# Three weight tiles of a decoder step are prepared earlier: a load in front of the memory wait, a high part in front of the gates' tanh, low parts in front of key tiles and gate rows

## The chip, the cores and the metric

The kernel runs on one core of a Trainium2 chip. Its time is the device time of one execution in microseconds (us); the profile's span runs from the first to the last instruction of the core and is a little shorter. Engines are called by their names or by the profile's: TensorE (PE, its weight loads PEld), VectorE (DVE), ScalarE (ACT), GpSimd (POOL) and SyncE (SP), whose queue issues most of the loads.

## The reference

One inference step of a one-layer decoder trunk, for a prompt of 256 tokens and 8 samples of 8 tokens (320 tokens in all, width 2048). In f32:

```python
def prompt_layer(x, mem, norm_g, w_in, ...):
    (q_nsa, cmp_kv, sel_kv, win_kv, g_nsa, z_nsa, q_moba, moba_kv, z_moba,
     q_mem, z_mem, g_merge) = in_projection(x, norm_g, w_in)       # rmsnorm(x) @ w_in
...
    kc, vc, kc_end = compress_tokens(cmp_kv, phi_pos, phi_w1, phi_w2)
    o_nsa = nsa_prompt(...)                                         # compressed, selected and window attention
    o_moba = moba_prompt(...)
    mem_kv = (rmsnorm(mem, mem_norm_g) @ w_mem_kv).reshape(b, mem.shape[1], 2, MEM_HEADS, HEAD_DIM)
    o_mem = cross_attend(...)
    y = merge_branches(...)                                         # gates * (branches @ w_br) @ w_out
```

The samples do the same with caches of 256 past tokens. `compress_tokens` puts each block of 32 rows (the samples' own and those gathered from the cache by a page table, 2 pages of 128 rows for each of 8 sequences) through a small MLP. All of it is matrix products with 144 weight tiles of 2048 x 128, and the attentions between them.

## The kernel before

**Weight tiles.** The weights come as a stream of tiles, 1 MB each. A tile is called (u, j) here: buffer u, 0 or 1, and number j; they are used in the order (0,0), (1,0), (0,1), (1,1) and so on. Each goes through four steps:

- *load*: `weight_tile(u, j)` on SyncE's queue copies it into `raw[:, u]`. It waits until low part (u, j-1) is done (`lo_ready`), since that one reads the buffer.
- *high part*: `split_hi(u, j)` on ScalarE writes `w_hi[:, u]`, the tile rounded for the fast matmul. It waits for the load and until TensorE is through with tile (u, j-1) (`mm_done`).
- *low part*: `split_lo(u, j)` on VectorE writes `w_lo[:, u]`, `raw` less `w_hi`.
- *matmuls*: `part(u, j, ...)` on TensorE, three products for each of 16 blocks (high by high, high by low, low by high), 48 matmuls. It waits for the low part and until its PSUM bank is free (`w_free`).

Each engine runs through an order that is written out by hand, and each queue is in order: what waits holds up all that stands behind it on the same engine.

**Stages around the change.** Tiles j = 0 to 3 (`J_K`) give the keys; VectorE scales each with `inv`, the inverse root of the tokens' norm (`key_tile`, L800). Beside it, `m_hi` and `m_lo` are the two parts of the memory tokens, and `inv_m` their factor. The gates' logits lie in bank P0; ScalarE takes their tanh, which needs another function table than the roots before it, and VectorE makes `gate_rows` of them. Tiles j = 4 to 7 (`J_MEM`) are the memory's keys and values; j = 8, 9 (`J_CMP`) the rows to be compressed; j = 10 to 15 (`J_Q`) and (0,16) to (0,19) queries; (1,16) to (1,19) (`J_PHI`) the weights of the small MLP.

**Pages.** The cached rows for the small MLP come into `cmp_t`, two copies of 128 KB for each of 16 pages, sequence b and page n. Their memory is in use until the memory stage is over, so SyncE waits for `mm_done` of its last tiles (the memory wait, L338) and then issues a page in front of each load. ScalarE makes `c_hi` of them in two parts for the keys: sequences 0 to 4 in front of `split_hi(0, 15)`, and the rest behind `split_hi(1, 15)`, for which it waits until the last page has landed (`cmp_in2`, L605). VectorE makes the second `c_lo` of it (`cmp_low`, L940) in front of `query_tile(0, 15)`, which also holds `split_lo(0, 16)`.

Of the kernel before, what the change touches and what calls it, by code (L numbers as in the profile page):

```python
# [13 lines left out]
D_MODEL, SEQ, DEC_BATCH, DEC_SEQ, PAST, PAGE = 2048, 256, 8, 8, 256, 128  # L14
# [10 lines left out]
PAGES = PAST // PAGE  # L25
# [8 lines left out]
J_K, J_MEM, J_CMP, J_Q, J_PHI, J_V, J_Z, J_G0, J_MRG, J_OUT, J_END = 0, 4, 8, 10, 16, 20, 24, 32, 40, 64, 72  # L34
# [44 lines left out]
def build(nc, A):  # L79
    ctx = ExitStack()  # L80
    with ctx:
# [215 lines left out]
        def _(sp):  # L297
            def weight_tile(u, j):
                sp.wait_ge(lo_ready[u], j + 1)
                sp.dma_start(raw[:, u, :, :].rearrange("p k c -> p (k c)"),  # L300
                             A["stream"][bass.ds(j * 2 + u, 1), :, :].rearrange("a p c -> p (a c)")
                             ).then_inc(raw_ready[u], 16)

            def weight_tiles(j0, j1):
                with sp.Fori(j0, j1) as j:
                    for u in range(2):
                        weight_tile(u, j)
# [4 lines left out]
            def page_of(b, n):  # L312
                return sp.value_load(pages[0:1, b * PAGES + n:b * PAGES + n + 1], min_val=0, max_val=A["n_pool"] - 1)

            def compression_page(b, n):
                page = page_of(b, n)
                for c in range(2):
                    sp.dma_start(cmp_t[:, c, 2 * b:2 * b + 2, n * PAGE:(n + 1) * PAGE],
                                 A["cmp_pages"][bass.ds(page, 1), c, :, :, :].rearrange("a p g r -> p (a g) r")).then_inc(cmp_in if b < FIRST_SEQS else cmp_in2, 16)
# [15 lines left out]
            weight_tiles(2, J_MEM + 4)  # L335
            weight_tiles(J_CMP, J_CMP + 1)

            for u in range(2):  # L338
                sp.wait_ge(mm_done[u], J_MEM + 5)
            sp.wait_ge(pages_in, 16)  # L340
            for b in range(DEC_BATCH):
                for n in range(PAGES):
                    compression_page(b, n)
                    weight_tile(n, J_CMP + 1 + b)
            weight_tiles(J_CMP + 1 + DEC_BATCH, J_V)
            weight_tile(0, J_V)
            sp.wait_ge(lo_ready[1], J_V + 1)
            for n in range(4):
# [153 lines left out]
        def _(act):  # L502
            def split_hi(u, j):

                act.wait_ge(raw_ready[u], j * 16 + 16)
                act.wait_ge(mm_done[u], j + 1)
                nc.scalar.activation(w_hi[:, u], raw[:, u], ACT.Copy).then_inc(hi_ready[u], 1)  # L507
# [53 lines left out]
            nc.scalar.activation(inv_m[:], rt[:, 0, 0:N_MEM], ACT.Sqrt).then_inc(rms_r, 1)  # L561
            act.wait_ge(im_v, 1)
            nc.scalar.activation(st[:, 10:12], st[:, 8:10], ACT.Sqrt).then_inc(im_r, 1)
            act.wait_ge(g_turned, 1)
            nc.scalar.activation(gate_rows[:], P0[:, 0:384].rearrange("p (n c) -> p n c", c=P)[:, :, 0:NG],
                                 ACT.Tanh, scale=0.5).then_inc(g_tanh, 1)
# [8 lines left out]
                                     tb[:, 0:256].rearrange("p (n d) -> p n d", n=2), ACT.Copy).then_inc(v_rows_rdy, 1)  # L575
                act.dma_start(A["kv_out"][bass.ds(m + 12, 1)].rearrange("a p c -> p (a c)"), v_tmp[:, u, :]).then_inc(v_out[u], 16)

            with act.Fori(0, 2) as k:
                for u in range(2):
                    split_hi(u, k + (J_MEM + 1))  # L580
            with act.Fori(0, 2) as k:
                for u in range(2):
                    split_hi(u, k + (J_MEM + 3))
# [180 lines left out]
        def _(dve):  # L764
            ch = Chain(dve, dve_chain)

            def split_lo(u, j):

                dve.wait_ge(hi_ready[u], j + 1)
                nc.vector.tensor_tensor(w_lo[:, u], raw[:, u], w_hi[:, u].bitcast(f32), ALU.subtract).then_inc(lo_ready[u], 1)  # L770
# [12 lines left out]
            def inverse_root(n, out, r_sem, count):  # L783


                v, t, y = rt[:, 0, 0:n], rt[:, 1, 0:n], out[:, 0:n]
                dve.wait_ge(r_sem, count)
                ch.link(nc.vector.reciprocal(y, y))
                ch.link(nc.vector.tensor_tensor(t, y, y, ALU.mult))
                ch.link(nc.vector.tensor_tensor(t, t, v, ALU.mult))  # L790
                ch.link(nc.vector.tensor_scalar(t, t, -0.5, 1.5, ALU.mult, ALU.add))
                ch.link(nc.vector.tensor_tensor(y, y, t, ALU.mult))

            def low_part(lo, x, hi, gain, k0, k1, ready, done):
                for kb in range(k0, k1):
                    dve.wait_ge(ready, kb + 1)
                    nc.vector.scalar_tensor_tensor(lo[:, kb, :], x[:, kb, :], gains[:, gain, kb:kb + 1], hi[:, kb, :].bitcast(f32),  # L797
                                                   ALU.mult, ALU.subtract).then_inc(done, 1)

            def key_tile(n, bk, j):  # L800
                dve.wait_ge(mm_done[n % 2], j + 2)
                nc.vector.tensor_tensor(kv_t[:, 4 + n, :], bk[:, 0:TOK], inv[:], ALU.mult).then_inc(w_free[n % 2], 1)
# [54 lines left out]
            root_input(TOK, P1[:, 0:TOK], rms_v)  # L857
            split_lo(1, 2)
            inverse_root(TOK, inv, rms_r, 1)
            low_part(m_lo, m_t, m_hi, 1, 12, 16, hi_m, lo_m)  # L860
            key_banks = (W[0], W[1], S0, S1, S2, OB, W[0], W[1])
            for n in range(4):
                key_tile(n, key_banks[n], n // 2)
            dve.wait_ge(gn_done, 1)
            nc.vector.tensor_tensor(v_tmp[:, 0, :], P0[:, 0:TOK], inv[:], ALU.mult).then_inc(gn_copied, 1)
            split_lo(0, 3)
            key_tile(4, key_banks[4], 2)
            for n in range(1, 4):
                add_quarter(m_sq, n, m_squared, m_summed)
# [7 lines left out]
            root_input(N_MEM, P1[:, 0:N_MEM], rms_v)  # L877
            nc.vector.tensor_scalar(st[:, 8:10], P1[:, N_MEM:N_MEM + 2], 1.0 / D_MODEL, EPS, ALU.mult, ALU.add).then_inc(im_v, 1)
            inverse_root(N_MEM, inv_m, rms_r, 2)
            v, y, t = st[:, 8:10], st[:, 10:12], st[:, 12:14]  # L880
            dve.wait_ge(im_v, 1)
            dve.wait_ge(im_r, 1)
# [12 lines left out]
            for k in range(2):  # L895
                for u in range(2):
                    dve.wait_ge(mm_done[u], J_MEM + 2 + k)
                    nc.vector.tensor_tensor(kv_t[:, 12 + 2 * k + u, 0:N_MEM], ((S0, S1), W)[k][u][:, 0:N_MEM], inv_m[:], ALU.mult).then_inc(w_free[u], 1)
                    split_lo(u, J_MEM + 1 + k)

            def value_tile(u, j, m, n, scale):
                dve.wait_ge(mm_done[u], j + 2)
# [851 lines left out]
```

## Time and profile before

| | |
|---|---|
| median of 3 runs | 1117.95 us (1117.31 to 1118.41) |
| profiled execution | 1117.67 us, of which the span is 1115.8 |
| TensorE busy | 1101.6 us, 99% of the span |
| VectorE busy | 606.5 us, 54% |
| ScalarE busy | 418.3 us, 37% |
| moved by DMA | 202.04 MB, 181 GB/s in the mean |
| mean granted clock of TensorE | 0.996 of full |

TensorE is busy nearly all of the time, but a busy TensorE can still start a tile late by a few tenths of a microsecond. These places are seen only in the timeline, as a start that comes later than the usual step from one matmul to the next.

### The profile page before, as it was taken

What the parts mean: (1) busy time and instruction counts of PE and PEld (TensorE: products, weight loads), DVE (VectorE), ACT (ScalarE), POOL (GpSimd) and SP (SyncE); (2) the same over time, 40 slices, a digit from 0 to 9 for tenths busy, and PEclk for the clock granted to TensorE, in tenths of its full rate; (3) what the DMA queues carried; (4) which work ended last, traced back from release to release, by engine and by line L of the source; (5) the groups of instructions that cost most, each with busy time, mean ns of one, the idle gap of its engine ahead of it and who ended that gap; (6) DMA issues with size and microseconds to landing.
All of it is one profiled execution on the core that took longest, in us unless ns stands there. A gap on an engine that the chain in (4) does not pass through costs nothing.

```text
span 1115.8 us, 19420 instructions
## 1 busy us (share of the span) xinstructions
PE 1101.6 (99%) x8032; PEld 1078.8 (97%) x8032; DVE 606.5 (54%) x881; ACT 418.3 (37%) x558; POOL 66.1 (6%) x121
## 2 busy tenths in 40 slices
PE   8999999999999999999999999999999999999996
PEld 7998999999999999999999999999999999999996
DVE  6974443546446767664545457454454454454445
ACT  6633322424335544443333344333333333333332
POOL 0014000000000000000101000000000000002220
PEclk9999999999999999999999999999999999999998
DMA  8545775544445233249888744544444444464442
GB/s 290 192 169 192 245 264 191 183 149 156 163 151 173 98 114 114 89 160 302 278 302 283 267 167 160 178 158 161 170 166 162 171 147 144 151 243 149 148 150 95
DMA packets 64225, 202.04 MB, mean 181 GB/s; under 512 B 6662, under 2 KB 35878, under 8 KB 45846
## 3 DMA queue, kind: packets, MB, share of 16 engines
q1 hardware_dynamic: 59176, 186.63, 48.3%
q0 software_dynamic: 2400, 10.89, 2.8%
q10 hardware_dynamic: 2574, 3.46, 0.9%
q8 instruction: 55, 0.90, 0.3%
q14 instruction: 20, 0.16, 0.0%
HBM read 193.61 MB, written 11.53 MB: 184 GB/s over the span
## 4 chain that ended last, share of the span: by engine, by line
PE 90%; DVE 4%; DMA 3%; SPq 1%; ACT 1%; issue 1%; DVEq 0%; POOL 0%; ACTq 0%
PE bank L1274 26%; PE bank L1276 25%; PE bank L1275 25%; DMA raw<-in_stream 2%; DVE w_lo L770 1%; PE bank L1603 1%; PE bank L1379 1%; PE bank L1374 1%; PE bank L1353 1%; PE bank L1352 1%; PE bank L1351 1%; DVE m_lo L797 1%; DMA kt_mem<-in_mem_k 1%; ACT w_hi L507 1%; PE bank L1518 0%
## 5 line engine op out<-in xcount | busy, mean ns | idle before, releaser
L507 ACT ACTIVATE w_hi<-raw 128x2048 fp32r<-128x2048 f32 x141 | 270.0, 1915 | 576.2 <-PE bank L1276 531.7
L1274 PE MATMUL bank<-h_hi,w_hi 128*128 128x320 f32 x1552 | 484.9, 312 | 1.0 <-DVE w_lo L770 1.0
L1276 PE MATMUL bank<-h_hi,w_lo 128*128 128x320 f32 x1552 | 479.6, 309 | 0.0
L1275 PE MATMUL bank<-h_lo,w_hi 128*128 128x320 f32 x1552 | 479.5, 309 | 0.0
L770 DVE TENSOR_TENSOR w_lo<-raw,w_hi 128x2048 fp32r<-128x2048 f32 x141 | 327.7, 2324 | 180.7 <-ACT w_hi L507 180.6
L1274 PEld LDWEIGHTS bank<-h_hi,w_hi 128*128 128x128 f32 x1552 | 291.4, 188 | 5.8 <-issue 4.0
L1275 PEld LDWEIGHTS bank<-h_lo,w_hi 128*128 128x128 f32 x1552 | 291.5, 188 | 0.4
L1276 PEld LDWEIGHTS bank<-h_hi,w_lo 128*128 128x128 f32 x1552 | 291.3, 188 | 0.0
L1275 PE MATMUL bank<-oz_lo,w_hi 128*128 128x320 f32 x256 | 78.9, 308 | 0.0
L1276 PE MATMUL bank<-oz_hi,w_lo 128*128 128x320 f32 x256 | 78.8, 308 | 0.0
L1274 PE MATMUL bank<-oz_hi,w_hi 128*128 128x320 f32 x256 | 78.8, 308 | 0.0
L1274 PE MATMUL bank<-mrg_both,w_hi 128*128 128x320 f32 x224 | 69.0, 308 | 0.0
L1275 PE MATMUL bank<-mrg_both,w_hi 128*128 128x320 f32 x224 | 69.0, 308 | 0.0
L1276 PE MATMUL bank<-mrg_both,w_lo 128*128 128x320 f32 x224 | 69.0, 308 | 0.0
L1148 DVE TENSOR_TENSOR g<-bank,inv 128x320 f32<-128x320 f32 x32 | 15.7, 491 | 71.9 <-PE bank L1276 71.9
L1274 PEld LDWEIGHTS bank<-oz_hi,w_hi 128*128 128x128 f32 x256 | 48.0, 188 | 0.0
L1275 PEld LDWEIGHTS bank<-oz_lo,w_hi 128*128 128x128 f32 x256 | 48.0, 188 | 0.0
L1276 PEld LDWEIGHTS bank<-oz_hi,w_lo 128*128 128x128 f32 x256 | 48.0, 188 | 0.0
L1274 PEld LDWEIGHTS bank<-mrg_both,w_hi 128*128 128x128 f32 x224 | 42.0, 188 | 0.0
L1275 PEld LDWEIGHTS bank<-mrg_both,w_hi 128*128 128x128 f32 x224 | 42.0, 188 | 0.0
L1276 PEld LDWEIGHTS bank<-mrg_both,w_lo 128*128 128x128 f32 x224 | 42.0, 188 | 0.0
L1103 DVE TENSOR_TENSOR g_t<-bank,inv 128x320 f32<-128x320 f32 x16 | 7.9, 492 | 47.2 <-PE bank L1276 47.2
(338 smaller groups left out, 1098.5 us busy)
## 6 DMA issues: line engine op xcount, KB each, us to landing
raw<-in_stream SPq DMA_DIRECT2D x141, 1024.0 KB, 5.0
cmp_t<-in_cmp_pages SPq DMA_DIRECT2D x32, 128.0 KB, 4.2
kt_moba<-in_moba_k SPq DMA_DIRECT2D x16, 256.0 KB, 4.7
kt_mem<-in_mem_k SPq DMA_DIRECT2D x8, 512.0 KB, 5.9
vs_moba<-in_moba_v SPq DMA_DIRECT2D x16, 256.0 KB
vs_mem<-in_mem_v SPq DMA_DIRECT2D x8, 512.0 KB
out_win_old<-in_cache_win POOLq DMA_DIRECT2D x8, 512.0 KB, 3.7
raw<-in_stream SPq DMA_DIRECT2D x11, 256.0 KB, 8.7
```

Source lines behind the costliest of these rows:

```text
L507: nc.scalar.activation(w_hi[:, u], raw[:, u], ACT.Copy).then_inc(hi_ready[u], 1)
L770: nc.vector.tensor_tensor(w_lo[:, u], raw[:, u], w_hi[:, u].bitcast(f32), ALU.subtract).then_inc(lo_ready[u], 1)
L797: nc.vector.scalar_tensor_tensor(lo[:, kb, :], x[:, kb, :], gains[:, gain, kb:kb + 1], hi[:, kb, :].bitcast(f32), ALU.mult, ALU.subtract). ...
L1148: nc.vector.tensor_tensor(g12[:, u, br, :], W[u][:, 0:TOK], inv[:], ALU.mult).then_inc(w_free[u], 1)
L1274: nc.tensor.matmul(out[:, 0:n], w_hi[:, u, kb, :], hi[:, kb, :], start=(kb == first), stop=False)
L1275: nc.tensor.matmul(out[:, 0:n], w_hi[:, u, kb, :], lo[:, kb, :], start=False, stop=False)
L1276: mm = nc.tensor.matmul(out[:, 0:n], w_lo[:, u, kb, :], hi[:, kb, :], start=False, stop=(kb == last))
L1351: nc.tensor.matmul(out[:], m_hi[:, kb, rows], high, start=(kb == 0), stop=False)
L1352: nc.tensor.matmul(out[:], m_lo[:, kb, rows], high, start=False, stop=False)
L1353: mm = nc.tensor.matmul(out[:], m_hi[:, kb, rows], low, start=False, stop=(kb == KB - 1))
L1374: nc.tensor.matmul(out[:, 0:used], w_hi[:, 1, s, :], c_hi[:, s, 0:used], start=(s == 0), stop=False, skip_group_check=True)
L1379: mm = nc.tensor.matmul(out[:, 0:used], w_lo[:, 1, s, :], c_hi[:, s, 0:used], start=False, stop=(s == CMP_STRIDE - 1), skip_group_check=True)
```

## The change

Four places change their order. On SyncE, load (0,9) goes in front of the memory wait; the order of the loads stays as it is, and in the loop over pages each load now stands in front of the page that it stood behind. On ScalarE, high part (0,5) goes in front of the gates' tanh. On VectorE, low part (0,3) goes in front of the last four `m_lo` and of key tiles 2 and 3, and low part (0,5) in front of the last steps for the memory rows' factor and the gate rows.

```diff
@@ SyncE
+            weight_tile(0, J_CMP + 1)
             for u in range(2):
                 sp.wait_ge(mm_done[u], J_MEM + 5)
             sp.wait_ge(pages_in, 16)
             for b in range(DEC_BATCH):
-                for n in range(PAGES):
-                    compression_page(b, n)
-                    weight_tile(n, J_CMP + 1 + b)
-            weight_tiles(J_CMP + 1 + DEC_BATCH, J_V)
+                compression_page(b, 0)
+                weight_tile(1, J_CMP + 1 + b)
+                compression_page(b, 1)
+                weight_tile(0, J_CMP + 2 + b)
+            weight_tile(1, J_CMP + 1 + DEC_BATCH)
+            weight_tiles(J_CMP + 2 + DEC_BATCH, J_V)
...
@@ ScalarE
             nc.scalar.activation(st[:, 10:12], st[:, 8:10], ACT.Sqrt).then_inc(im_r, 1)
+            split_hi(0, J_MEM + 1)
             act.wait_ge(g_turned, 1)
...
-            with act.Fori(0, 2) as k:
-                for u in range(2):
-                    split_hi(u, k + (J_MEM + 1))
+            split_hi(1, J_MEM + 1)
+            for u in range(2):
+                split_hi(u, J_MEM + 2)
...
@@ VectorE
             inverse_root(TOK, inv, rms_r, 1)
+            key_banks = (W[0], W[1], S0, S1, S2, OB, W[0], W[1])
+            for n in range(2):
+                key_tile(n, key_banks[n], n // 2)
+            split_lo(0, 3)
             low_part(m_lo, m_t, m_hi, 1, 12, 16, hi_m, lo_m)
-            key_banks = (W[0], W[1], S0, S1, S2, OB, W[0], W[1])
-            for n in range(4):
+            for n in range(2, 4):
                 key_tile(n, key_banks[n], n // 2)
             dve.wait_ge(gn_done, 1)
             nc.vector.tensor_tensor(v_tmp[:, 0, :], P0[:, 0:TOK], inv[:], ALU.mult).then_inc(gn_copied, 1)
-            split_lo(0, 3)
...
             inverse_root(N_MEM, inv_m, rms_r, 2)
+            split_lo(0, J_MEM + 1)
             v, y, t = st[:, 8:10], st[:, 10:12], st[:, 12:14]
...
-                    split_lo(u, J_MEM + 1 + k)
+                    if k or u:
+                        split_lo(u, J_MEM + 1 + k)
```

VectorE behind the inverse root of the tokens' norm (L770 and L774 are low part (0,3), L802 and L806 the key tiles; line numbers move by four). Before:

```order
L797 SCALAR_TENSOR_TENSOR m_lo<-m_t,gains,m_hi 128x256 [waits hi_m,dve_chain]
L797 SCALAR_TENSOR_TENSOR m_lo<-m_t,gains,m_hi 128x256 [waits hi_m] x3
L802 TENSOR_TENSOR kv_t<-bank,inv 128x320 [waits mm_done0]
L802 TENSOR_TENSOR kv_t<-bank,inv 128x320 [waits mm_done1]
L802 TENSOR_TENSOR kv_t<-bank,inv 128x320 [waits mm_done0]
L802 TENSOR_TENSOR kv_t<-bank,inv 128x320 [waits mm_done1]
L865 TENSOR_TENSOR v_tmp<-bank,inv 128x320 [waits gn_done]
L770 TENSOR_TENSOR w_lo<-raw,w_hi 128x2048 [waits hi_ready0]
```

And VectorE at the same place in the changed kernel:

```order
L806 TENSOR_TENSOR kv_t<-bank,inv 128x320 [waits mm_done0,dve_chain]
L806 TENSOR_TENSOR kv_t<-bank,inv 128x320 [waits mm_done1]
L774 TENSOR_TENSOR w_lo<-raw,w_hi 128x2048 [waits hi_ready0]
L801 SCALAR_TENSOR_TENSOR m_lo<-m_t,gains,m_hi 128x256 [waits hi_m] x4
L806 TENSOR_TENSOR kv_t<-bank,inv 128x320 [waits mm_done0]
L806 TENSOR_TENSOR kv_t<-bank,inv 128x320 [waits mm_done1]
L872 TENSOR_TENSOR v_tmp<-bank,inv 128x320 [waits gn_done]
```

The low part has moved past four `m_lo`, two key tiles and the gates' `v_tmp`.

SyncE's queue where the pages begin (the two rows of L305 end the loop of loads up to (1,8); L313 reads the page table and carries the memory wait):

```order
 L305 REGISTER_ALU
 L305 COMPARE_AND_BRANCH
+L300 DMA raw<-in_stream 128x2048 [waits lo_ready0]
 L313 TENSOR_LOAD pages [waits pages_in,mm_done1,mm_done0]
 L313 ISA x2
```

Load (0,9) is new in front of the wait.

SyncE's queue where the pages end, before: load (0,16), the last page (the table read and two copies, L318), load (1,16).

```order
L300 DMA raw<-in_stream 128x2048 [waits lo_ready0]
L313 TENSOR_LOAD pages
L313 ISA x2
L318 ISA
L318 DMA cmp_t<-in_cmp_pages 128x2x128
L318 ISA
L318 DMA cmp_t<-in_cmp_pages 128x2x128
L300 DMA raw<-in_stream 128x2048 [waits lo_ready1]
```

And on SyncE in the changed kernel: load (1,16), the last page, load (0,17).

```order
L300 DMA raw<-in_stream 128x2048 [waits lo_ready1]
L313 TENSOR_LOAD pages
L313 ISA x2
L318 ISA
L318 DMA cmp_t<-in_cmp_pages 128x2x128
L318 ISA
L318 DMA cmp_t<-in_cmp_pages 128x2x128
L300 DMA raw<-in_stream 128x2048 [waits lo_ready0]
```

The last page has moved behind load (1,16), which waits for `lo_ready1`.

## Rows read from the trace of the kernel before

**Rows 1.** The page: granted clock in 40 slices (tenths), and the chain's shares

```profile
PEclk9999999999999999999999999999999999999998
...
PE 90%; DVE 4%; DMA 3%; SPq 1%; ACT 1%; issue 1%; DVEq 0%; POOL 0%; ACTq 0%
```

**Rows 2.** Timeline of PE at three tile starts: start, duration, instruction, [idle before, releaser]

```profile
55.83 0.31 PE L1276 MATMUL bank<-h_hi,w_lo 128*128 128x320 f32 x1
56.37 0.38 PE L1274 MATMUL bank<-h_hi,w_hi 128*128 128x320 f32 x1 [0.22 <-DVE w_lo L770]
...
82.83 0.28 PE L1276 MATMUL bank<-m_hi,w_lo 128*128 128x256 f32 x1
83.47 0.36 PE L1274 MATMUL bank<-m_hi,w_hi 128*128 128x256 f32 x1 [0.37 <-DVE w_lo L770]
...
130.22 0.31 PE L1275 MATMUL bank<-h_lo,w_hi 128*128 128x320 f32 x1
130.37 0.31 PE L1276 MATMUL bank<-h_hi,w_lo 128*128 128x320 f32 x1
131.42 0.41 PE L1274 MATMUL bank<-h_hi,w_hi 128*128 128x320 f32 x1 [0.74 <-DVE w_lo L770]
```

**Rows 3.** Timeline of DVE between 50 and 130 us

```profile
50.35 1.68 DVE L797 SCALAR_TENSOR_TENSOR m_lo<-m_t,gains,m_hi 128x256 fp32r<-128x256 f32 x4
...
79.27 0.42 DVE L792 TENSOR_TENSOR inv_m<-inv_m,rt 128x256 f32<-128x256 f32 x1
...
81.05 2.28 DVE L770 TENSOR_TENSOR w_lo<-raw,w_hi 128x2048 fp32r<-128x2048 f32 x1
...
113.08 2.29 DVE L770 TENSOR_TENSOR w_lo<-raw,w_hi 128x2048 fp32r<-128x2048 f32 x1 [3.14 <-ACT w_hi L507]
...
129.07 2.29 DVE L770 TENSOR_TENSOR w_lo<-raw,w_hi 128x2048 fp32r<-128x2048 f32 x1 [4.36 <-ACT w_hi L507]
```

**Rows 4.** Timeline of ACT: high parts (0,3), (0,5) and (0,9)

```profile
49.20 1.92 ACT L507 ACTIVATE w_hi<-raw 128x2048 fp32r<-128x2048 f32 x1 [2.28 <-PE bank L1276]
...
77.73 1.92 ACT L507 ACTIVATE w_hi<-raw 128x2048 fp32r<-128x2048 f32 x1
...
127.12 1.92 ACT L507 ACTIVATE w_hi<-raw 128x2048 fp32r<-128x2048 f32 x1 [7.36 <-DMA raw<-in_stream]
```

**Rows 5.** Timeline of SyncE's queue: load (0,9); last page; loads from (1,16) on

```profile
119.15 0.60 SPq L300 DMA_DIRECT2D raw<-in_stream  x1
...
214.57 1.28 SPq L318 DMA_DIRECT2D cmp_t<-in_cmp_pages  x2
220.53 14.59 SPq L300 DMA_DIRECT2D raw<-in_stream  x3
```

**Rows 6.** Timeline of ACT, DVE and PE, around the second `c_hi` and tile (0,16)

```profile
219.26 2.13 ACT L599 ACTIVATE c_hi<-cmp_t 128x2304 fp32r<-128x2304 f32 x1 [1.08 <-DMA cmp_t<-in_cmp_pages]
...
221.43 2.56 DVE L932 TENSOR_TENSOR c_lo<-cmp_t,c_hi 128x2304 fp32r<-128x2304 f32 x1 [0.93 <-ACT c_hi L599]
...
225.25 2.29 DVE L770 TENSOR_TENSOR w_lo<-raw,w_hi 128x2048 fp32r<-128x2048 f32 x1 [0.86 <-ACT w_hi L507]
...
230.08 0.31 PE L1274 MATMUL bank<-h_hi,w_hi 128*128 128x320 f32 x1
```

**Rows 7.** What reads and writes `cmp_t`: the pages' DMAs, issue to landing

```profile
DMA to landing us min/median/max: 3.1/4.2/8.6
```

**Rows 8.** Waits of PE, the longest: us in total, times, longest

```profile
PE bank L1617 <- DVE y_diag L1221: 1.7, 1, 1.7
```

**Rows 9.** Windows, L1292 then L1617: stretch, length, PE, PEld busy (x), clock, DMA, GB/s

```profile
3.70:4.70 1.00, 1.00 (x7) 1.00 (x7) 1.00 0.83 235
...
5.70:6.70 1.00, 1.00 (x11) 1.00 (x10) 1.00 0.97 354
...
1103.00:1104.00 1.00, 0.53 (x4) 0.46 (x4) 1.00 0.00 0
1108.00:1109.20 1.20, 1.06 (x4) 0.93 (x4) 0.50 0.54 201
```

## The prediction

> **What bounds the kernel now.** I read the page first: the chain of work that ended last is 90% TensorE [rows 1], so a change counts only where it moves TensorE. Then I read TensorE's timeline for steps longer than its usual one. A tile of 128 weight columns is 48 matmuls (16 blocks of rows, three products each), one every 0.147 us (0.15 as printed) [rows 2], 7.04 us in all. Between 42 and 280 us I found three starts that come late because a low part (`w_lo`, from `split_lo`) was late [rows 2]:
> - tile (0,3): last matmul before it at 55.83, first at 56.37; the free step would be 0.15, so 0.39 us are lost;
> - tile (0,5): 82.83 to 83.47; a step of a 256-column tile is 0.11, so 0.53 us are lost;
> - tile (0,9): 130.37 to 131.42; 0.90 us are lost.
>
> Together 1.82 us. After each, TensorE runs without a break, and VectorE, ScalarE and SyncE wait for it tile by tile. So time won at one place moves everything behind it earlier by as much, and so does time lost. Below, all times are those of the trace of before; the shift from earlier places is left out, since it moves both sides of each comparison.
>
> **The change part by part.** No instruction of an engine is added or removed, and no byte is loaded more. Only order changes, in four places.
>
> *Low part (0,3) in front of the last four `m_lo` and of key tiles 2 and 3.* It must come 0.39 us earlier. The four `m_lo` that it passes took 1.68 us on VectorE [rows 3], and the high part that it needs ended at 49.20 + 1.92 = 51.12 [rows 4], about when VectorE is through with key tiles 0 and 1. So it starts near 51.2 and TensorE finds it ready at 55.98. What it passes is 2.2 us later: `m_lo` 12 to 15 are wanted by TensorE only with the memory tiles at about 72, and all of this work is done before the next low part, as before. Gain 0.39.
>
> *High part (0,5) in front of the gates' tanh, low part (0,5) in front of the memory factor and the gate rows.* In before, the high part started at 77.73 [rows 4], which is also when TensorE let go of buffer 0, so the ScalarE move by itself wins nothing; it keeps the tanh and its table load from standing in front. VectorE is through with `inv_m` at 79.27 + 0.42 = 79.69, the high part ends at 77.73 + 1.92 = 79.65, so the low part can start at 79.7 in place of 81.05 [rows 3], 1.35 earlier where 0.53 are wanted. Behind it wait four operations on `st`, the gate rows and key tile 12. The tanh is done some 2 us after the high part, while VectorE still has the low part. GpSimd gets the gate rows a little under 2 us later, and they are wanted only by the attention stage. Gain 0.53.
>
> *Load (0,9) in front of the memory wait.* SyncE waits until the last memory tile is done before the first page of the compression cache, and load (0,9) stood behind that page: issued at 119.15 [rows 5], and its high part could start at 127.12 only, after 7.36 us idle for the load [rows 4]. Now it goes out when low part (0,8) is done, 113.08 + 2.29 = 115.4 [rows 3]. Even at the 7.97 us that it took before (119.15 to 127.12) it would land at 123.4; TensorE lets go of buffer 0 at about 123.8, which then sets the high part, 3.4 us earlier than now where 0.90 are wanted. Gain 0.90. Load (1,9) now has one page in front of it in place of two, and waits for low part (1,8) alone, so I see nothing late there.
>
> *The pages slip by one load.* This is the part that costs. The loop over pages was "page, then load"; to keep the order of loads, it became "load first", so each page now stands one load further back: the last page stood between loads (0,16) and (1,16), and now stands behind (1,16). SyncE's queue is in order, and load (1,16) waits for low part (1,15); it was issued at 220.53 [rows 5]. In before, the last page went out at 214.57 [rows 5] and ScalarE, idle for 1.08 us because of it, could start `c_hi` at 219.26, 4.69 us after the issue [rows 6]. So the page already came last there; ScalarE had no slack, only TensorE had. After the change:
> - loads follow each other by a tile, so the page is issued 7.04 later: 214.57 + 7.04 = 221.61, which is 1.08 behind load (1,16), time for one read of the page table and the two copies;
> - `c_hi` starts 221.61 + 4.69 = 226.30 (same load in flight in front of it, nothing else new);
> - `c_lo` starts 2.17 behind it (219.26 to 221.43): 228.47 [rows 6];
> - low part (0,16) stands behind `c_lo` and query tile 10. In before it began at 225.25 after 0.86 idle, so VectorE was free for it at 224.39, 2.96 behind `c_lo` [rows 6]. Now 228.47 + 2.96 = 231.43. Its high part, behind `c_hi` on ScalarE (2.13 + 1.92 us), is there at about 230.3;
> - TensorE starts 2.35 behind the start of a low part (129.07 to 131.42) [rows 2, 3]: 233.78.
>
> TensorE wants tile (0,16) at 230.08 [rows 6]. So it now waits 3.70 us where it waited for nothing. It is paid once: load (0,17) then goes out at about 233.7 and has until 240.8, when TensorE lets go of buffer 0, and all that follows is placed against TensorE as before. The other pages slip by a tile too; the first part of `c_hi`, which reads those of the first five sequences, stands more than two tiles behind the last of them.
>
> What is unknown is the landing of that page. Pages took 3.1 to 8.6 us from issue to landing, 4.2 in the middle [rows 7]; I take what this same page took, since a load of 1 MB goes in front of it by as much as now. The ends give a wait of 2.6 and of 8.1 us.
>
> Sum: -0.39 - 0.53 - 0.90 + 3.70 = +1.88 us. The profiled execution took 1117.67 us (span 1115.8 and 1.87 around it), 0.28 under the median of 1117.95. So 1119.55 against its own time, and **1119.8 us** as a median, 0.17% more. A measurement of this kernel can tell about 0.2%, 2.2 us, from no change; this lies just inside.
>
> **The rivals.**
>
> *A. As worked out (0.50).* 1119.8; its own range 1119.2 to 1120.4.
>
> *B. The wait also costs TensorE its clock (0.38).* The granted clock is full in all slices but the last [rows 1], but no wait of TensorE in the trace is longer than 1.7 us [rows 8]. Near the end, after that wait of 1.7 us, the four matmuls of L1617 ran at 0.50, which is 1.2 GHz, and took 1.06 us, where the same four at full clock (2.4 GHz) took 0.53 [rows 9]. A wait of 3.7 us in the middle of dense work is longer than that. Against it: before that fall TensorE's work had been thin for a while, and here it is dense up to the wait's first moment. How long a low clock lasts under dense work no row shows by the clock's column; the nearest is the start, where L1292 made 7 matmuls in a microsecond at 3.7 and 11 at 5.7 [rows 9], though the column says 1.00 at both. Its first matmul is at 1.7; if that slow pace held until shortly before 5.7, some 3.9 us went at half speed, and 1.9 us were lost; this is an estimate. So 1121.7, slower; from a stall of about 3 us on this may decide.
>
> The Trainium skill's Perfetto Trace Analysis, under Matmul Optimizations, says that the matmul engine scales its power with its use and that matmuls should therefore run back to back. By that rule a hole in a dense stretch costs more than its own length, and the sum would be that of B rather than of A. The trace agrees at its end and has no such hole in its middle.
>
> *C. The last page is in time, and only the gain is left (0.06).* The change would do just what it says: 1117.95 - 1.82 = 1116.1, not slower. For that the page would have to be there 3.7 us sooner than worked out, within 1 us of its issue, and no page came in under 3.1 [rows 7]; or SyncE's order would have to be other than the listing shows. I keep it small.
>
> *D. One gain does not come (0.06).* If load (1,9) or the key tiles bring a new wait in place of the old, up to 0.9 us are missing: 1120.7.
>
> **How the numbers follow.** The likeliest is A, 1119.8. For 8 in 10 the range goes down to the shortest landing (a wait of 2.6: 1118.7) and up over B with a second stretch of lowered clock or a page later by 1 us: 1122.8. Faster by over 0.2% (under 1115.7) is only C with more luck than it needs: 0.02. Within 0.2% (1115.7 to 1120.2): most of A and all but a little of C, 0.47. Slower: B, D and the upper edge of A, 0.51.
>
> **What would show it.** In the changed profile: TensorE's steps at tiles (0,3), (0,5) and (0,9) are 0.15, 0.11 and 0.15, and its row for waits on `w_lo` loses these three, with tile (0,9) starting 1.8 us earlier, near 129.6. Then, near 228.3 (230.08 - 1.82), a gap to about 232.0 before tile (0,16), put down to VectorE's `w_lo`; ScalarE idle about 8 us before the second `c_hi`, released by the page's load; the last page's two issues behind the load that waits for low part (1,15). The granted clock in the 4 us behind the gap, 1.00 or 0.50, tells A from B. I am wrong if `c_hi` starts before 222, if the gap is under 2.5 us, or if one of the three old gaps is still there.

## The result, and the profile after

| | before | changed |
|---|---|---|
| median | 1117.92 us (7 runs, 1116.66 to 1118.41) | 1121.97 us (7 runs, 1120.85 to 1124.22) |
| profiled execution | 1117.67 us, span 1115.8 | 1122.06 us, span 1120.3 |
| TensorE busy | 1101.6 us | 1104.0 us |

The ratio is 1.0036, 95% interval 1.0026 to 1.0045: 0.36% slower, 4.05 us by the medians. The forecast was 1119.8 with a range of 1118.7 to 1122.8, and 0.51 for slower. The time lies in the range, but at its upper case, rival B (1121.7), and not at the one that was called likeliest.

The three old places first. TensorE's timeline in the changed kernel, at the starts of tiles (0,3), (0,5) and (0,9), against [rows 2]:

```profile
56.12 0.31 PE L1284 MATMUL bank<-h_hi,w_lo 128*128 128x320 f32 x1
56.27 0.31 PE L1282 MATMUL bank<-h_hi,w_hi 128*128 128x320 f32 x1
...
82.69 0.28 PE L1284 MATMUL bank<-m_hi,w_lo 128*128 128x256 f32 x1
82.80 0.28 PE L1282 MATMUL bank<-m_hi,w_hi 128*128 128x256 f32 x1
...
129.59 0.31 PE L1284 MATMUL bank<-h_hi,w_lo 128*128 128x320 f32 x1
129.74 0.31 PE L1282 MATMUL bank<-h_hi,w_hi 128*128 128x320 f32 x1
```

The steps are 0.15, 0.11 and 0.15: all three late starts are gone. Now the new one, in front of tile (0,16), and where the step changes back later in the same tile:

```profile
228.15 0.31 PE L1284 MATMUL bank<-h_hi,w_lo 128*128 128x320 f32 x1
231.83 0.64 PE L1282 MATMUL bank<-h_hi,w_hi 128*128 128x320 f32 x1 [3.37 <-DVE w_lo L774]
232.26 0.47 PE L1283 MATMUL bank<-h_lo,w_hi 128*128 128x320 f32 x1
232.53 0.47 PE L1284 MATMUL bank<-h_hi,w_lo 128*128 128x320 f32 x1
...
236.79 0.47 PE L1282 MATMUL bank<-h_hi,w_hi 128*128 128x320 f32 x1
237.06 0.38 PE L1283 MATMUL bank<-h_lo,w_hi 128*128 128x320 f32 x1
237.27 0.31 PE L1284 MATMUL bank<-h_hi,w_lo 128*128 128x320 f32 x1
237.42 0.31 PE L1282 MATMUL bank<-h_hi,w_hi 128*128 128x320 f32 x1
```

TensorE stands still for 3.68 - 0.15 = 3.53 us, and then takes 0.267 us from one matmul to the next instead of 0.147, until 237.06. Both prices can be seen here without any model. The windows say the same in the column of the clock (stretch, length, busy time with counts of PE, PEld, DVE, ACT, POOL, then PEclk, DMA share, GB/s):

```profile
229.00:230.00 1.00, 0.00 (x0) 0.00 (x0) 1.00 (x3) 1.00 (x1) 0.00 (x0) 1.00 0.00 0
230.00:231.00 1.00, 0.00 (x0) 0.00 (x0) 1.00 (x1) 0.47 (x1) 0.00 (x0) 0.68 0.00 0
231.00:232.00 1.00, 0.17 (x1) 0.17 (x2) 1.00 (x2) 0.00 (x0) 0.00 (x0) 0.50 0.00 0
...
236.00:237.00 1.00, 1.00 (x5) 1.00 (x5) 0.00 (x0) 0.00 (x0) 0.00 (x0) 0.50 0.96 369
237.00:238.00 1.00, 1.00 (x7) 1.00 (x7) 0.00 (x0) 0.00 (x0) 0.00 (x0) 0.90 1.02 434
238.00:239.00 1.00, 1.00 (x9) 1.00 (x8) 0.00 (x0) 0.00 (x0) 0.00 (x0) 1.00 0.55 229
```

The granted clock falls from full (2.4 GHz) to 0.50 (1.2 GHz) at 230.4 (a stretch with the mean 0.68 was low for 0.64 of its 1.00 us), while TensorE is idle, and is back at 237.2, 6.8 us later; dense matmuls from 231.83 on did not lift it at once. At a step of 0.267 TensorE starts 3.7 matmuls in a microsecond, against 6.8 at 0.147; the counts in the rows (5 or 6, and 9) are higher, since they take in every matmul that overlaps the stretch.

Who was late is told by the other engines. SyncE's queue, ScalarE and VectorE in the changed kernel, against [rows 5, 6]:

```profile
218.74 0.34 SPq L300 DMA_DIRECT2D raw<-in_stream  x1
219.82 1.29 SPq L318 DMA_DIRECT2D cmp_t<-in_cmp_pages  x2
...
224.45 2.13 ACT L603 ACTIVATE c_hi<-cmp_t 128x2304 fp32r<-128x2304 f32 x1 [8.06 <-DMA cmp_t<-in_cmp_pages]
...
226.61 2.56 DVE L940 TENSOR_TENSOR c_lo<-cmp_t,c_hi 128x2304 fp32r<-128x2304 f32 x1 [7.90 <-ACT c_hi L603]
229.09 0.48 DVE L934 SCALAR_TENSOR_TENSOR q_t<-bank,inv 128x320 f32<-128x320 f32 x1
229.49 2.28 DVE L774 TENSOR_TENSOR w_lo<-raw,w_hi 128x2048 fp32r<-128x2048 f32 x1
```

The last page goes out 1.08 us behind load (1,16) and `c_hi` starts 4.63 us after it. ScalarE had waited 1.08 us for this page and now waits 8.06. Behind it stand `c_lo`, the query tile and low part (0,16), one after the other, and TensorE at the end. Read from right to left, TensorE's `[3.37 <-DVE w_lo]` and VectorE's `[7.90 <-ACT c_hi]` lead to `[8.06 <-DMA cmp_t]` in two steps; TensorE's own row blames VectorE, which did nothing late by itself.

One more row closes the account: ScalarE's high part (0,17), which waits for TensorE to be through with tile (0,16).

```profile
241.64 1.92 ACT L510 ACTIVATE w_hi<-raw 128x2048 fp32r<-128x2048 f32 x1 [11.17 <-PE bank L1284]
```

It stands 9.81 us behind TensorE's first matmul of that tile at 231.83. In the trace of before the same two starts, 230.08 and 237.38, are 7.30 apart. So tile (0,16) lost 2.51 us after it had started.

The sum in the two profiled executions: this one was 0.3 us behind at 41.7 us already, because of the first loads (its wait for `x_t` was 1.7 us, before 1.4). From there to tile (0,16) it came from 0.3 behind to 228.30 against 230.08 [rows 6], so the three places gave 1.78 + 0.3 = 2.08. Then 0.3 - 2.08 + 3.53 + 2.51 = +4.26 of the 4.5 between the spans. ScalarE's high parts bear it out: the one at 507.37 in before stands at 511.62, 4.25 later, and the one at 643.86 at 648.29, 4.43 later. So the rest lies in the samples' stage between them, where executions of one kernel differ by more than that (below).

### The profile page after: what moved, and what is told of

It reads as the page before. It is cut to its first block, busy times and chain, and to the rows that moved or that the text cites. A ratio compares the mean times of both kernels' runs of the same rounds, so it can differ in the third digit from the quotient of the medians.

```text
span 1120.3 us, 19407 instructions
## 1 busy us (share of the span) xinstructions
PE 1104.0 (99%) x8032; PEld 1081.1 (97%) x8032; DVE 606.2 (54%) x881; ACT 418.1 (37%) x558; POOL 65.8 (6%) x121
## 4 chain that ended last, share of the span: by engine, by line
PE 95%; DMA 2%; SPq 1%; DVE 1%; issue 0%; ACT 0%; DVEq 0%; ACTq 0%
PE bank L1282 27%; PE bank L1283 26%; PE bank L1284 26%; PE bank L1611 1%; PE bank L1387 1%; PE bank L1382 1%; DMA x_t<-in_x_t 1%; PE bank L1361 1%; PE bank L1360 1%; PE bank L1359 1%; PE bank L1305 1%; DMA kt_mem<-in_mem_k 1%; PE bank L1526 0%; PE bank L1449 0%; PE bank L1384 0%; PE bank L1617 0%
## 5 line engine op out<-in xcount | busy, mean ns | idle before, releaser
L774 DVE TENSOR_TENSOR w_lo<-raw,w_hi 128x2048 fp32r<-128x2048 f32 x141 | 327.7, 2324 | 174.5 <-ACT w_hi L510 174.4
```

## The experiments

*Which part costs: four kernels side by side* (before: 1118.21 us, 27 runs).

**The last page put back.** The changed kernel, only the end of SyncE's loop over pages:

```diff
                 compression_page(b, 0)
-                weight_tile(1, J_CMP + 1 + b)
+                if b < DEC_BATCH - 1:
+                    weight_tile(1, J_CMP + 1 + b)
                 compression_page(b, 1)
+                if b == DEC_BATCH - 1:
+                    weight_tile(1, J_CMP + 1 + b)
                 weight_tile(0, J_CMP + 2 + b)
```

> The changed kernel with one line of SyncE's order put back: the last page goes out in front of load (1,16) again, and all else stays changed. Queue theory (the loss is the last page behind load (1,16)): no wait of TensorE in front of tile (0,16), the granted clock stays at 1.00 there, and only the three gains are left: 1.8 us under before, 1116.1. Rival (the loss comes from the earlier loads and splits themselves, by contention of transfers or by VectorE's order): the kernel stays above 1120.

1116.33 us (11 runs, 1115.29 to 1117.57), ratio 0.998 (0.9971 to 0.9989). ScalarE and SyncE's queue there (`x4` are the last two pages):

```profile
218.03 2.13 ACT L606 ACTIVATE c_hi<-cmp_t 128x2304 fp32r<-128x2304 f32 x1 [2.21 <-DMA cmp_t<-in_cmp_pages]
...
212.21 3.31 SPq L318 DMA_DIRECT2D cmp_t<-in_cmp_pages  x4
218.17 7.53 SPq L300 DMA_DIRECT2D raw<-in_stream  x2
```

`c_hi` starts 6.4 us earlier than in the changed kernel, and between 30 and 250 us TensorE has no wait at all. Moving one page by one place in a queue gives back 5.6 us by the medians (5.9 when each kernel is taken against the kernel before measured beside it). The queue theory holds; the rival, that the earlier loads and splits bring the loss, does not.

**SyncE's part alone** on the kernel before.

> The kernel before with SyncE's part of the change alone. Queue theory: it gains 0.9 at tile (0,9), waits 3.5 us in front of tile (0,16) and loses about 2.4 us more to a clock of 0.50 behind that wait: +5.0, 1122.9. Rival (the splits bring the loss): about 1117.

1122.64 us (5 runs, 1121.88 to 1124.52), ratio 1.0038 (1.0024 to 1.0052). TensorE stands still for 3.74 - 0.15 = 3.59 us in front of tile (0,16), and the clock is at 0.50 behind it:

```profile
233.00:234.00 1.00, 0.98 (x4) 0.98 (x5) 1.00 (x2) 0.00 (x0) 0.00 (x0) 0.52 0.11 16
...
236.00:237.00 1.00, 1.00 (x7) 1.00 (x6) 0.00 (x0) 0.00 (x0) 0.00 (x0) 0.77 0.97 410
```

The time is as expected, the clock's part of it is not. The clock falls at 233.04, just as TensorE takes up the tile (233.02), and is back at 236.46: low for 3.4 us, half as long as in the changed kernel, though the wait is as long. The high part (0,17) starts at 241.96, so the tile lost 241.96 - 233.02 - 7.30 = 1.64 us and not 2.4. The profiled execution took another 1.0 us more than that of before in the samples' stage.

**The high and low parts alone**: the changed kernel with SyncE's order of before.

> The changed kernel with SyncE's order of before: only the high and low parts are moved. Queue theory: the late starts of tiles (0,3) and (0,5) are gone, that of (0,9) stays: 0.9 us under before, 1117.0. Rival (the splits bring the loss): 1120 or more.

1116.82 us (11 runs, 1115.77 to 1117.37), ratio 0.9988 (0.9979 to 0.9997). As expected, and with a note on size: TensorE's steps at tile (0,9) in this kernel, where load (0,9) still stands behind the memory wait, were

```profile
129.23 0.31 PE L1281 MATMUL bank<-h_hi,w_lo 128*128 128x320 f32 x1
129.60 0.41 PE L1279 MATMUL bank<-h_hi,w_hi 128*128 128x320 f32 x1
```

0.22 us late, not 0.90. Issued at 118.01, its high part started at 125.31, 7.30 behind, against 7.97 in the trace of before. Two kernels below that leave SyncE's order as it was (two and a half, and one and a half more) show 0.40 and 0.68 in their profiles. So the third late start varies from execution to execution, here with the landing of one load; what the change wins there is 0.2 to 0.9 us.

**The last page put back, and the ScalarE move undone.**

```diff
             nc.scalar.activation(st[:, 10:12], st[:, 8:10], ACT.Sqrt).then_inc(im_r, 1)
-            split_hi(0, J_MEM + 1)
             act.wait_ge(g_turned, 1)
...
-            split_hi(1, J_MEM + 1)
-            for u in range(2):
-                split_hi(u, J_MEM + 2)
+            with act.Fori(0, 2) as k:
+                for u in range(2):
+                    split_hi(u, k + (J_MEM + 1))
```

> As the run with the last page put back, but high part (0,5) stays behind the gates' tanh on ScalarE. The prediction's step says that the ScalarE move wins nothing by itself, since TensorE lets go of buffer 0 only when the tanh is over: 1116.1, and no late start at tile (0,5). If it does matter, tile (0,5) starts up to 0.5 us late: 1116.6.

1115.95 us (11 runs, 1115.41 to 1117.67), ratio 0.9979 (0.997 to 0.9988), the same as with the move. ScalarE here, with the tanh in front of the high part, and then in the kernel with the move:

```profile
77.03 0.23 ACT L571 ACTIVATE gate_rows<-bank 128x72 f32<-128x72 f32 x1
77.16 1.92 ACT L513 ACTIVATE w_hi<-raw 128x2048 fp32r<-128x2048 f32 x1
```

```profile
77.05 1.92 ACT L513 ACTIVATE w_hi<-raw 128x2048 fp32r<-128x2048 f32 x1 [1.49 <-PE bank L1287]
78.99 1.28 ACT L572 ACT_TABLE_LOAD   x1
```

With the move ScalarE idles 1.49 us for TensorE and starts the high part at the same time, and tile (0,5) starts without a late step in both. One of the four moves of the change won nothing; what tile (0,5) gained came from VectorE's order.

*Is it the page's lateness, or what stands behind it?* (before: 1117.80 us, 21 runs)

**Pages one load late, order swapped behind them.** On the changed kernel, high part (0,16) goes in front of the second `c_hi`, and query tile 10 with low part (0,16) in front of the second `c_lo`:

```diff
+            split_hi(0, J_PHI)
             act.wait_ge(cmp_in2, 16 * PAGES * 2 * (DEC_BATCH - FIRST_SEQS))
             act.wait_ge(own_cmp, 4)
             act.wait_ge(pos_in, 16)
             cmp_high(0, 2 * FIRST_SEQS, 2 * SEQS + 1)
-            split_hi(0, J_PHI)
...
+            query_tile(0, J_PHI - 1, q_t[:, 10, :])
             cmp_low(0, 2 * FIRST_SEQS, 2 * SEQS + 1, 2)
-            for u in range(2):
-                query_tile(u, J_PHI - 1, q_t[:, 10 + u, :])
+            query_tile(1, J_PHI - 1, q_t[:, 11, :])
```

> The changed kernel with the pages still one load late, but high part (0,16) in front of the second c_hi on ScalarE, and query tile 10 with low part (0,16) in front of the second c_lo on VectorE. Queue theory: the late page holds nothing up that TensorE wants soon, since c_lo is wanted only one tile later: no wait in front of (0,16) and the time of the run with the last page put back, 1116.1. If the page were too late for tile (1,16) as well, TensorE waits there instead and the time is over 1117.

1117.10 us (11 runs, 1115.56 to 1119.41), ratio 0.9989 (0.998 to 0.9998): no wait in front of (0,16) or (1,16), but 0.8 us more than the kernel with the page put back. Its profile had 3.6 us of waits for the samples' key loads near 500 to 630 us, where others had 0.2 to 1.7. So both were run once more, side by side (before: 1117.88).

> The kernel with the last page put back in front of load (1,16), once more, beside the run with the swapped order: 2.1 us under before. If it and the swapped order are the same in this stage, as their profiles show, both come out alike.

> The kernel with pages one load late and the order swapped behind them, once more. It came out 0.8 us over the run with the page put back, though neither waits in front of tile (0,16); its profile had 3.6 us of waits for the samples' key loads. If that was chance, it now lies within 0.5 us of the other; if the later pages cost something elsewhere, it is 0.8 us over it again.

They came out at 1116.29 (1115.56 to 1117.88) and 1116.49 us (1115.55 to 1118.54), ratios 0.9988 and 0.999. The 0.8 us did not come again. The traces show where such differences arise: from the high part near 507 us to the one near 644, the samples' stage, before took 136.5 us, the two profiled executions of this kernel 139.9 and 138.2, those of the kernel with the page put back 137.8 and 136.8. In both traces of the swapped order `c_hi` still starts near 224 us (224.64 and 224.02), 5 later than in before. So a page that is 5 us late costs nothing by itself that could be told: it costs because the work that TensorE wants next stood behind it on ScalarE and VectorE.

*How long a wait costs the clock too.*

**Only VectorE's order swapped**, so that the wait is shorter.

> The changed kernel with only VectorE's order swapped: low part (0,16) in front of the second c_lo, the high part still behind c_hi. High part ready at 228.4, low part started then, TensorE 2.35 later at 230.8 where it wants 228.3: a wait of 2.4 in place of 3.5. Clock theory A (the clock falls with any wait of over 2 us): 2.4 + 2.4 - 1.8 = +3.0, 1120.9. Clock theory B (only a wait near that of the changed kernel or longer does it): 2.4 - 1.8 = +0.6, 1118.5.

1119.97 us (11 runs, 1117.99 to 1122.77), ratio 1.0023 (1.0014 to 1.0032). Neither number alone: the executions reach from near that of theory B, 1118.5, to over that of theory A, 1120.9. In the profiled one (1117.99 us, the shortest of the 11) TensorE waited 2.65 - 0.15 = 2.50 us and the clock stayed full:

```profile
231.00:232.00 1.00, 1.00 (x8) 1.00 (x8) 1.00 (x1) 0.00 (x0) 0.00 (x0) 1.00 0.60 90
```

The next four kernels are the kernel before with nothing but more work on VectorE: low part (0,16) is written several times over with the same values (the half one writes 8 of its 16 blocks).

```diff
+            dve.wait_ge(hi_ready[0], J_PHI + 1)
+            ch.link(nc.vector.tensor_tensor(w_lo[:, 0], raw[:, 0], w_hi[:, 0].bitcast(f32), ALU.subtract))
...
             split_lo(0, J_PHI)
```

**Two more.**

> The kernel before with low part (0,16) written three times (two more operations of 2.35 us on VectorE in front of the one that counts). 2.48 of these are hidden, so TensorE waits 2.2 us in front of tile (0,16) and for no other reason than VectorE. Theory A: +2.2 and 2.4 for the clock, 1122.5. Theory B: +2.2, 1120.1.

Two executions at 1120.09 and 1120.35, three at 1122.66, 1123.42 and 1123.74: the first two lie at the price of the wait (1120.0), the others 2.7 to 3.8 above. The profiled one is 1123.42. Behind a wait of 2.31 - 0.15 = 2.16 us, its windows show:

```profile
232.00:233.00 1.00, 0.54 (x3) 0.54 (x4) 1.00 (x3) 0.47 (x1) 0.00 (x0) 0.95 0.00 0
...
234.00:235.00 1.00, 1.00 (x6) 1.00 (x5) 1.00 (x1) 0.00 (x0) 0.00 (x0) 0.50 0.67 221
...
236.00:237.00 1.00, 1.00 (x7) 1.00 (x7) 0.00 (x0) 0.00 (x0) 0.00 (x0) 0.85 1.12 434
```

Here the clock falls at the end of the stretch 232 to 233, when TensorE is at work again: TensorE took up tile (0,16) at 232.46. It is low for 3.4 us, and the tile loses 1.64 us (high part (0,17) at 241.40). That is not all that sets this execution apart: another 1.7 us come in the samples' stage (138.2 against 136.5). So the times alone overstate the clock's part, and for the other four executions, which have no trace, they don't prove what the clock did.

**Two and a half more**, a wait as long as that of the changed kernel.

> The same with two and a half operations more: a wait of 3.4 us, as long as the one of the changed kernel, without its pages, loads and splits. Both clock theories: the clock falls to 0.50 behind it and costs some 2.4: +5.8, 1123.7. If the clock holds here in most executions, what fell it in the changed kernel was not the length of the wait alone: 1121.3.

1124.13 us (5 runs, 1122.41 to 1124.57), ratio 1.0051 (1.0037 to 1.0065). A wait of 3.43 us from VectorE alone, with no page, load or split moved, also fells the clock, at 0.50 still in the stretch 238 to 239. The tile lost 243.31 - 233.27 - 7.30 = 2.74 us. With the clock held the time would be 1121.2. The executions lie at 1124.57, 1124.33 and 1124.13 with a mean clock of 0.994 to 0.995, and at 1122.77 and 1122.41 with 0.996 and 0.997, which is the mean clock of the kernel before (0.996 to 0.997): in those two the clock may have been held, or low for less long; no trace tells.

**One and a half more.**

> The kernel before with one and a half operations more in front of low part (0,16), 3.5 us of which 2.48 are hidden: a wait of 1.1 us. The run with two more showed the clock falling behind a wait of 2.2 us in some executions and not in others. If length decides, it holds here: +1.1, 1119.0, with the executions close together, and 1.00 behind the wait. If any wait in dense work can fell it, some executions lie 2.4 higher.

1119.60 us (11 runs, 1118.94 to 1120.79), ratio 1.0014 (1.0005 to 1.0023). The executions lie within 1.85 us, and behind the wait of 1.09 us the windows of the profiled one are at 1.00 throughout:

```profile
231.00:232.00 1.00, 0.95 (x6) 0.95 (x7) 0.40 (x1) 1.00 (x1) 0.00 (x0) 1.00 0.00 0
```

It lies 0.6 above what was expected. In its profile tile (0,16) starts at 231.05, 0.97 later than in before; the rest comes in the samples' stage (137.5 us against 136.5), the cause stays open.

**Three more.**

> The same with three operations more: a wait of 4.6 us. If length decides, the clock falls in every execution, and the time is before + 4.6 + 1.7 to 3.3, 1124.2 to 1125.8, with none near 1122.5, where it would be with the clock held.

1124.70 us (5 runs, 1124.28 to 1126.61), ratio 1.0057 (1.0043 to 1.0071). The wait is 4.64 - 0.15 = 4.49 us, and the clock falls here as well, once more only after TensorE has started again at 236.34. It is low for 3.4 us and the tile loses 1.64 us, as with two more:

```profile
236.00:237.00 1.00, 0.66 (x4) 0.67 (x5) 1.00 (x3) 0.00 (x0) 0.00 (x0) 1.00 0.00 0
237.00:238.00 1.00, 1.00 (x6) 1.00 (x5) 1.00 (x1) 0.00 (x0) 0.00 (x0) 0.51 0.65 115
...
240.00:241.00 1.00, 1.00 (x7) 1.00 (x7) 0.00 (x0) 0.00 (x0) 0.00 (x0) 0.79 1.05 369
```

None of the five is near 1122.5, where it would be with the clock held, and their mean clocks are 0.994 and 0.995. Only one execution of each kernel has a trace: in the traces the clock held behind waits of 1.1 and 2.5 us and fell behind waits of 2.2, 3.4, 3.5, 3.6 and 4.5. The other executions can only be judged by their times and mean clocks, and by these a wait of 1.1 us cost the clock in none of 11, one of 2.2 to 2.5 in some, one of 3.4 to 3.6 in most (13 of 17 executions of the changed kernel, of SyncE's part alone and of two and a half more have a mean clock of 0.993 to 0.995, four have 0.996 or 0.997), and one of 4.5 in all five. This is a likely reading, not a shown one.

## Why the prediction was right or wrong

**The three gains: right, a little small.** 1.82 us were forecast and 2.08 came in the profiled pair. The term was mis-sized in one way: a first matmul after a wait takes longer than the usual step before the second can follow (56.37 to 56.59 in the trace of before, 0.22 in place of 0.147), 0.07 to 0.10 at each of the three places, and I had counted the late start alone. At tile (0,9) the gain is 0.2 to 0.9 from profile to profile, so another pair could show less; the three runs with the page put back lie 1.6 to 2.3 us under the kernel before measured beside them.

**The ScalarE move wins nothing: right**, shown by undoing it.

**The slipped page: right**, step by step. Forecast was a page 1.08 behind load (1,16), `c_hi` 4.69 later (4.63), `c_lo` 2.17 later (2.16), low part 2.96 later (2.88), TensorE 2.35 later (2.34), a wait of 3.70 (3.53). The kernel with the page back and the one with the swapped order both take the wait away, the one by the cause, the other by what stood behind it.

**The clock: this is the step that failed.** The prediction put the clock held (A, 0.50) before the clock lost (B, 0.38), with the reason that TensorE works densely "up to the wait's first moment". The runs show the opposite: with dense work on both sides, waits of 3.4 to 4.5 us cost the clock in all four profiled executions and, by times and mean clocks, in most of the others, and one of 2.16 us did in the profiled execution. That dense work stood before the wait was no protection. No row of before showed the 3 us from which, it was said under B, a stall "may decide"; a shorter one was enough. The price was better judged than the chance, with some luck: 1.9 us were taken from the first matmuls of the kernel, 2.51 were measured at tile (0,16), 0.16 of it the slow first matmul, and the other four traces with a fallen clock show 1.64 three times and 2.74. With the measured gains, wait and price the sum is 1117.92 - 2.08 + 3.53 + 2.51 = 1121.88, against a measured 1121.97.

The Trainium skill's TensorE: Matmul & The Clock Gate, under "HAM oscillation — how this bites in real kernels", tells of a kernel whose bursts of matmuls each start at the low clock because a wait for a load of about 3 to 5 us stands between them. The traces agree (0.50 behind waits of 3.5 and 4.5 us) and go below it: a wait of 2.16 us was enough in the profiled execution.

**Range and chances.** The forecast for "slower" (0.51) was close to even, since A lay at the edge of what can be told: most of it was B (0.38), which was not held the likeliest, and that the time fell into the range is owed to B too, since it lies above A's own 1119.2 to 1120.4. Had B been weighed as the runs now say, the forecast would have been 1121.7 and slower. The lower end was worked out a little unevenly: the wait for the shortest landing (2.6) took 3.1 against the median of 4.2 us, though the 3.70 beside it rests on this page's own 4.69; against that the shortest gives 2.1. The range was not put to the test there.

**What stays open.** What decides, for a wait of 2.2 to 2.5 us, whether the clock falls in an execution; only that the times of one kernel spread as if it did both was seen (1118.0 to 1122.8 with a wait of 2.5), and that a trace with 2.5 us held the clock where one with 2.2 lost it. The same holds for the waits of 3.4 to 3.6 us in four executions: the two fastest of the changed kernel (1120.85 and 1121.09) had a mean clock of 0.996 against 0.993 in the profiled one, and lie 1.5 and 1.7 us above where a held clock would put them (1119.37). A shorter low stretch, which cost 1.64 in three other traces, fits, and a clock that held is not excluded; only a trace of such an execution would tell, and there is none. Why the samples' stage takes from 136.3 to 139.9 us from trace to trace, which blurs every comparison by times, is open as well. The mean clock is a weak witness by itself: the execution with two more operations at 1120.35 had 0.995.

## What to carry to other kernels

When an item in an in-order queue is pulled forward, list everything that slips back by a place to make room, and follow the last of it to its reader: here three late starts worth 2 us were closed, and the one page at the end of the loop cost 6. If the reader can't be fed sooner, look at what stands behind it on its engine and put first what TensorE wants next. And price a wait of TensorE in dense work at its length plus the clock: here one of 1.1 us cost its length alone, and in five of the six traces with 2.2 us or more the clock added 1.6 to 2.7 us.

## What the runs showed of the hardware that was not expected

- The granted clock can fall after the wait is over. In the kernels with two and with three more operations it fell 0.4 to 0.7 us after TensorE had begun dense work again, and that work then ran at 0.50 for 3.4 us. In the changed kernel it fell during the wait, 1.5 us before its end, and stayed low for 6.8 us, 5.4 of them under matmuls.
- At 0.50 a matmul of 320 columns takes 0.267 us from start to start, at full clock 0.147: a factor of 1.8, not 2. The low clock costs 0.12 us for each such matmul.
- A longer wait isn't followed by a longer low stretch: 3.5 us of wait gave 6.8 us of low clock in the changed kernel's profile, 3.6 us gave 3.4 with SyncE's part alone, and 4.5 us gave 3.4 with three more. What went along with the length in the five traces was when the clock fell: 1.5 and 1.0 us before TensorE came back (changed kernel, two and a half more) it stayed low for 6.8 us, and 0.0 to 0.7 us after (SyncE's part alone, two more, three more) for 3.4. The reason was not tested.
